# Four reorderings in a two-block transformer kernel: turned probabilities, value columns, gate evictions, and one root

## The edit

The gate product begins one step earlier, and ACT reads a finished pair of gate sums in the step of the product's last part, not in the next; DVE's use of them moves with it. The value columns are made in the order 2, 3, 4, 5, 0, 1. The attention half's root and its reciprocal come after four of the eight state-space chunks. In the second block's layers, ACT copies the turned probabilities of unit s - 2 ahead of the exp of unit s.

```diff
-GLU_AT = 12
+GLU_AT = 11
...
-                for j in range(6):
-                    use = USE0["v_b", 0] + j
+                for i, j in enumerate((2, 3, 4, 5, 0, 1)):
+                    use = USE0["v_b", 0] + i
                     t0, col = windows[j // 2], (j % 2) * 512
                     pe.wait_ge(bank_free, use - 3)
...
-                    if s >= GLU_AT + 3 and (s - GLU_AT) % 3 == 0 and s <= GLU_AT + 12:
-                        gates((s - GLU_AT) // 3 - 1)
+                    if s - GLU_AT in (2, 5, 8, 11):
+                        gates((s - GLU_AT) // 3)
...
-                for j in range(6):
-                    dve.wait_ge(made, 21 + j)
+                for i, j in enumerate((2, 3, 4, 5, 0, 1)):
+                    dve.wait_ge(made, 21 + i)
                     if j == 0:
                         dve.wait_ge(c_done, 16)
-                    dve.tensor_scalar(vv[:, j // 2, (j % 2) * 512:(j % 2) * 512 + 512], bank(USE0["v_b", 0] + j)[:, :],
+                    dve.tensor_scalar(vv[:, j // 2, (j % 2) * 512:(j % 2) * 512 + 512], bank(USE0["v_b", 0] + i)[:, :],
                                       rstd_t[:, j // 2:j // 2 + 1], None, ALU.mult).then_inc(bank_free, 1)
...
-                    if s >= GLU_AT + 4 and (s - GLU_AT - 1) % 3 == 0 and s <= GLU_AT + 13:
-                        t = (s - GLU_AT - 1) // 3 - 1
+                    if s - GLU_AT in (3, 6, 9, 12):
+                        t = (s - GLU_AT) // 3 - 1
                         z_twice(2 * t)
                         z_twice(2 * t + 1)
...
-                for c in range(8):
+                for c in range(4):
                     ssm_out(c)
                 root(rstd_a[:, :], A[1], a_summed, 1, 1024)
+                for c in range(4, 8):
+                    ssm_out(c)
                 root(rstd_s[:, :], A[0], summed, 8, 1024, eps4)
...
-                for c in range(8):
+                for c in range(4):
                     ssm_low(c)
                 invert(rstd_a[:, :], 1)
+                for c in range(4, 8):
+                    ssm_low(c)
                 invert(rstd_s[:, :], 2)
...
                         s = z - Z_UNIT
+                        if 2 <= s < U + 2:
+                            copy_turned(s - 2)
                         if 0 <= s < U:
                             weigh(s)
-                        if 2 <= s < U + 2:
-                            copy_turned(s - 2)
                         if 3 <= s < U + 3:
                             take(s - 3)
```

## The computation

```python
# first block
kv = (rmsnorm(kv_a, kv_a_norm) @ w_kv_b).reshape(bsz, L, 8, 256)   # keys and values
p  = softmax(where(mask, s * scale, min)); o = p @ v
g  = gelu(y);  ya = g * sigmoid(g @ w_glu + b_glu)                  # gates of the state-space half
y  = concatenate([rmsnorm(ya, out_norm_ssm), rmsnorm(yb, out_norm_attn)])
h  = h + y @ w_out;  h = h + conv_ffn(rmsnorm(h, ffn_norm), ...)
# second block, each of two layers: three softmax attentions and one stick-breaking attention
p = softmax(where(mask, s, -1e30)); o = p @ v
```

## Baseline

| | before |
|---|---|
| median of 3 runs | 3728.03 us (3727.52 to 3743.22) |
| the profiled execution | 3726.59 us |
| its span | 3724.8 us |
| PE busy | 3596.1 us (97%) |
| DVE busy | 2437.0 us (65%) |
| ACT busy | 1728.0 us (46%) |
| mean granted clock of PE | 0.979 |

### Profiler output for the unedited kernel

The page is one execution under the profiler, slowest core; times in us unless marked ns, Lnnn a source line. Parts: engine busy times, 40 slices in busy tenths (PEclk is TensorE's granted clock), DMA queues, the critical chain, the costliest instruction groups (busy, mean ns, idle before and its releaser), DMA issues. The chain is left out here.

```text
span 3724.8 us, 56085 instructions
## 1 busy us (share of the span) xinstructions
PE 3596.1 (97%) x23128; PEld 3255.6 (87%) x23128; DVE 2437.0 (65%) x3618; ACT 1728.0 (46%) x2283; POOL 278.1 (7%) x316
## 2 busy tenths in 40 slices
PE   6988999999999999999999999999999999999998
PEld 6977889899998988998888888889899888888887
DVE  8765666566566665566766767765556577576676
ACT  4334444344444444445544535543544555454453
POOL 6640000000000220001000000022000100000000
PEclk9988999999999999999999999999999999999999
DMA  4221445555555453343555555544434355555554
GB/s 175 91 81 46 156 177 180 189 186 180 191 184 184 152 193 137 138 163 129 187 189 192 190 192 187 188 158 176 163 144 139 140 184 186 186 187 184 189 180 151
DMA packets 90942, 616.44 MB, mean 165 GB/s; under 512 B 10048, under 2 KB 12864, under 8 KB 33344
## 3 DMA queue, kind: packets, MB, share of 16 engines
q1 hardware_dynamic: 90688, 612.85, 46.2%
HBM read 610.72 MB, written 2.10 MB: 165 GB/s over the span
## 5 line engine op out<-in xcount | busy, mean ns | idle before, releaser
L2343 DVE TENSOR_TENSOR wlo<-raw,whi 128x2048 fp32r<-128x2048 f32 (+3 forms) x421 | 922.8, 2192 | 297.9 <-ACT whi L2163 291.7
L1879 PE MATMUL gemm<-x_pair,whi 128*128 128x512 f32 x2816 | 997.8, 398 | 8.8 <-DVE x_pair L2506 5.1
L2163 ACT CAST whi<-raw 128x2048 fp32r<-128x2048 f32 (+3 forms) x422 | 767.1, 1820 | 270.6 <-DMA raw<-in_stream_dram 267.1
L1880 PE MATMUL gemm<-x_pair,wlo 128*128 128x256 f32 x2816 | 791.6, 281 | 0.0
L1879 PEld LDWEIGHTS gemm<-x_pair,whi 128*128 128x128 f32 x2816 | 530.2, 188 | 133.9 <-issue 5.5
L1880 PEld LDWEIGHTS gemm<-x_pair,wlo 128*128 128x128 f32 x2816 | 534.2, 190 | 0.8
L1879 PE MATMUL gemm<-f_pair,whi 128*128 128x512 f32 x1408 | 494.3, 396 | 0.0
L1880 PE MATMUL gemm<-f_pair,wlo 128*128 128x256 f32 x1408 | 395.0, 281 | 0.0
L1565 DVE TENSOR_TENSOR wlo<-raw,whi 128x2048 fp32r<-128x2048 f32 (+2 forms) x149 | 330.2, 2216 | 85.2 <-ACT whi L1499 84.9
L1499 ACT CAST whi<-raw 128x2048 fp32r<-128x2048 f32 (+2 forms) x150 | 276.1, 1842 | 99.4 <-DMA raw<-in_stream_dram 99.4
L1879 PEld LDWEIGHTS gemm<-f_pair,whi 128*128 128x128 f32 x1408 | 264.1, 188 | 63.1 <-DVE wlo L2343 0.2
(11 more groups left out here) (526 smaller groups left out, 7154.2 us busy)
## 6 DMA issues: line engine op xcount, KB each, us to landing
raw<-in_stream_dram SPq DMA_DIRECT2D x446, 1024.0 KB, 4.8
raw<-in_stream_dram SPq DMA_DIRECT2D x96, 896.0 KB, 4.5
raw<-in_stream_dram SPq DMA_DIRECT2D x32, 768.0 KB, 4.2
raw<-in_stream_dram SPq DMA_DIRECT2D x16, 960.0 KB, 4.6
raw<-in_stream_dram SPq DMA_DIRECT2D x4, 952.0 KB, 4.7
xT<-in_hT_dram SPq DMA_DIRECT2D x4, 544.0 KB, 10.2
xT<-in_hT_dram SPq DMA_DIRECT2D x1, 2176.0 KB, 9.3
out_dram<-xT SPq DMA_DIRECT2D x3, 512.0 KB, 2.9
```

The lines of the kernel that those rows point to most:

```text
L1879: pe.matmul(both, whi[:, slot(n), k * P:k * P + P], pairs[:, :, c, :], start=(k == 0), stop=False, skip_group_check=True)
L1880: return pe.matmul(bank(use)[:, 0:T2], wlo[:, slot(n), k * P:k * P + P], pairs[:, 0, c, :], start=False, stop=(k == nk - 1), skip_group_ch ...
L2163: act.copy(whi[:, slot(n), 0:wide], raw[:, slot(n), 0:wide]).then_inc(w_hi, 1)
L2343: dve.tensor_tensor(wlo[:, slot(n), 0:wide], raw[:, slot(n), 0:wide], whi[:, slot(n), 0:wide].bitcast(F32), ALU.subtract).then_inc(w_lo, 1)
```

## Measured

The edit hardly moved the run time (-0.41%).

| | before | after |
|---|---|---|
| median | 3728.93 us (8 runs, 3724.62 to 3743.22) | 3715.76 us (8 runs, 3705.21 to 3720.13) |
| ratio | | 0.9959, 95% interval 0.9941 to 0.9976 |
| span of the profiled execution | 3724.8 us | 3713.9 us |
| PE busy | 3596.1 us | 3605.0 us |
| mean granted clock of PE | 0.979 | 0.981 |

The kernel is faster by 0.24% to 0.59%. PE's busy time rose by 8.9 us while the span fell by 10.9 us, so busy time can't be the measure here. The Trainium skill, in Perfetto Trace Analysis, in the note above § Sequencer Loop, calls matmul busy time a bad metric of how close a kernel is to its roofline (its upper limit of speed), because matmuls are pipelined. This trace agrees that busy time is no measure of the gain; it doesn't show that pipelining is the reason.

The account below looks back on a forecast made before the run. PE is busy nearly the whole span, so only its waits and the slow running behind them can be saved: 6.5 + 11 + 1 + 4 = 22.5 us, giving 3706 us, 3697 to 3717 in 8 of 10 cases.

Parts of the forecast that it names:

- Value columns: First block's value products: PE's 5.1 us wait for the first bank's eviction goes, plus about 1.5 us of slowed work; 6.5 us.
- Gates: First block's gates: PE's three waits, 8.4 us, shrink to 1 us; slow stretches behind two add 1.7 and 2.0 us; together 11 us.
- the earlier start: Gate product begun one step earlier: an uncovered step moves between end and beginning; 1 us counted for the shorter end.
- The 1 us that the forecast left as waiting at the gates: PE's next scores, transposes and value products cover ACT's reading of the gate sums, except 1 us.
- The root: Attention half's root: ACT waited 2.42 us for PE's last sum behind it, so it was off the path; 0 us.
- Turned copies: Second block's layers: of PE's 16.9 us waiting for copies, 0.13 to 0.26 us won at each of 18 waits; 4 us.
- The strongest way to a slower kernel: Copies push 96 exps back 0.26 us each, earlier gates meet unready low parts; only the value columns' gain left: 3746 us.

## Review

### Why the prediction was right in its direction and where it missed

**The main cause.** The kernel is faster because PE no longer stands still at the value columns and at the gates of the first block, and no longer runs at half clock behind those waits. The stretch from the first value product to the first attention score fell from 21.9 to 15.3 us, the one from there to the first output product from 96.1 to 83.0 us: 19.7 us in all. With the value columns alone reordered the first stretch took 15.2 us and the second its old 96.1 us; with the gates alone read in the same step, the first took 22.0 us and the second 82.9 us. The two gains add up.

**Value columns, forecast at 6.5 us: right.** 6.6 us were measured: the wait of 5.1 us, and by subtraction 1.5 us, because the products behind it ran at full clock and not at 0.62. One detail was otherwise: POOL was to be done by the time its two banks come, but DVE still waited 3.6 us for it (8.8 us before). PE's wait was gone all the same. The Trainium skill, in TensorE: Matmul & The Clock Gate, Part 1, says that PE is throttled by default and that activity releases the throttle. The traces agree at this place: 0.62 behind the wait, 1.00 without it.

**Gates, forecast at 11 us, and 1 us for the earlier start: near in the sum, wrong in the parts.** The stretch gave 13.1 us: 7.9 us for which PE no longer stood still, where the forecast had 7.4 us, and 5.2 us at a higher clock, where it had 3.7 us. The mean granted clock of the stretch rose from 0.80 to 0.84. It is all from reading the sums in the same step: with the start left at step 12 the stretch was just as short (82.9 against 83.0 us). The 1 us for the shorter end doesn't exist. The 1 us that the forecast left as waiting at the gates doesn't either; PE has no wait for a gate any more.

**The root, forecast at 0: right.** From the first output product to the root of the state-space half 18.0 us passed before and 17.7 us after, and to the root before the feed-forward part another 108.1 and 108.6 us. With the gates changed and the root left in its place the first of these was also 17.7 us.

**Turned copies, forecast at 4 us: this step failed.** It said that 0.13 to 0.26 us would be won at each of 18 waits. As much and more was won, and not kept. PE's wait fell from 16.9 to 10.1 us, and with the copies alone the compression stage of layer 0 passed 1.3 us sooner; but right behind it PE's granted clock fell to 0.72 and 0.50 (1.2 GHz, the lower of its two levels) where it had been 1.00 (2.4 GHz), and the lead was gone one weight tile later. This fall of the clock came in both layers of all three traces with the copies first, and in none of the five traces without. Later in the layer a lead was lost in the same way once more. With the copies alone PE stood still for 7.0 us less in the two mixers (the attention parts of the second block's two layers), at a granted clock of 0.97 instead of 0.99, and the mixers took 460.5 and 459.4 us against 460.4 and 458.6 us. Over all eight traces the two together took 919.1 to 919.9 us with the copies first, in three, and 917.5 to 921.4 us without, in five. The median alone couldn't have shown it: its ratio with the copies alone was 1.0000, but with an interval of 0.9975 to 1.0025, which is 9 us either way. The forecast took a shorter wait for a shorter path and left PE's clock out of this part, although it had counted the clock in the two others. What PE's clock answered to at this place stays open.

**The strongest way to a slower kernel**, exps pushed back by the copies and low parts not ready for the earlier gates, at 3746 us: it didn't happen. The attention stretch took 83.0 us with the gates begun earlier and 82.9 us without. ACT does wait for PE ahead of the copies now, 117.6 us in all where it was 4.3 us, but its wait for DVE ahead of the exps fell from 209.5 to 86.5 us, so the two together didn't grow.

**The size.** The time, 3715.76 us, lies near the top of the range of 3697 to 3717 us, 9.8 us above the forecast of 3706 us. Four of these are the copies' 4 us that didn't come. In the traces, the span's 10.9 us are the first block's 20.3 us, less 8.8 us in layer 0's feed-forward part and 0.6 us behind it. The 8.8 us are a term that the forecast didn't have: an execution runs a feed-forward part of the second block at 347 or at 353 ns for each pair of products, at a granted clock of 1.00 either way. The first trace of before had layer 0's part at 347 ns (780.5 us), the first trace after at 353 ns (789.3 us), 8.8 us against the gain (some 11.8 us at the slower pace, less 3.1 us that before had lost at the beginning of the part, where its clock was 0.66 and not 1.00). It isn't the change: the same changed kernel, run again, had that part at 347 ns (778.2 us), a span of 3706.2 us and a median of 3707.02 us, ratio 0.9934 (0.9911 to 0.9958); and the kernel before, run again, had no part at 347 ns and a span of 3735.3 us. Between traces of equal pace the change is worth 21.4 us and 18.6 us. That this comes near the forecast's 22.5 us is in part luck: the copies' 4 us are missing from it, the gates gave 1.1 us more than forecast, and parts that the diff doesn't touch moved by about 1 us each from trace to trace. What puts an execution into one pace or the other was not found.

### What to carry to other kernels

A wait of PE is worth its length and the slow stretch behind it: read the granted clock in the windows that follow, and count both. Before a shorter wait is counted as time, look for what releases the engine next and for whether the engine's clock stays up when its work is packed differently; here 6.8 us less of waiting was worth nothing. And cut two traces at the same instructions before a difference in the total is explained: two stretches gained 19.7 us, and a stretch that the diff doesn't touch moved by 8.8 us on its own.

### What the runs showed of the hardware that was not expected

Long runs of alternating products (512 and 256 columns) keep one of two paces, 347 or 353 ns for a pair, nearly from the beginning of a feed-forward part to its end, at a granted clock of 1.00 in both. Over the eight traces layer 0's part ran at 347 ns in three (780.5, 778.2 and 780.1 us) and at 353 ns in five (789.3 to 789.6 us); layer 1's ran at 347 ns nearly throughout in one (777.9 us), and at 353 ns in the others (789.4 to 790.6 us), in four of them with some 20 us at 347 ns at the beginning of these products. The first block's part was at 353 ns in all.

PE's granted clock can fall to 0.50 with hardly any idle time ahead: with the turned copies first, the longest wait of PE in the nine microseconds from 1391 us on is this, in the trace of the changed kernel:

```profile
1393.96 0.44 PE L1953 MATMUL att<-const,probs 128*128 128x128 f32 x2 [0.86 <-DVE probs L2422]
```

and the windows behind it read

```profile
1393.00:1397.00 4.00, 3.14 (x21) 0.87 0.67 262
1397.00:1401.00 4.00, 4.00 (x19) 0.50 0.75 262
1401.00:1405.00 4.00, 4.00 (x25) 0.78 0.01 2
```

while the kernel before, with a wait of 0.78 us at the same product, kept 1.00:

```profile
1415.97 0.41 PE L1949 MATMUL att<-const,probs 128*128 128x128 f32 x2 [0.78 <-ACT probs_t L2181]
```

```profile
1414.00:1418.00 4.00, 3.22 (x27) 1.00 0.52 166
1418.00:1422.00 4.00, 4.00 (x32) 1.00 0.93 324
```

This fall came in all six mixers that were traced with the copies first, and in none of the ten without. It cost about 1.65 us each time (7.9 against 6.3 us from one weight tile to the next).
